# Exchanging rotary partners by DMA copies between partitions in place of a TensorE permutation

**Profiler page.** One profiled execution on the slowest core, in us unless ns is written; L12 is line 12 of the kernel. 1 busy time (PEld: TensorE's weight loads), 2 busy tenths in 40 slices (PEclk: granted clock), 3 DMA queues, 4 the chain that ended last, 5 costly groups with the idle time before them and its releaser, 6 DMA issues.

```text
span 1233.1 us, 18530 instructions
## 1 busy us (share of the span) xinstructions
PE 1165.1 (94%) x6868; PEld 815.7 (66%) x6868; DVE 575.6 (47%) x1022; ACT 367.3 (30%) x673; POOL 85.0 (7%) x74
## 2 busy tenths in 40 slices
PE   4999999999979999999979999999999799999996
PEld 3987988888964444444459989888889744444443
DVE  3487866454543322222254878654445442422223
ACT  4445452332431111111044544532324411111111
POOL 3130110000000000000013201100000000000000
PEclk9999999999989999999999999999999899999999
DMA  9793332216668699999567532332157876999991
GB/s 290 217 313 138 115 133 95 104 69 229 265 292 355 241 407 424 425 423 427 212 233 235 167 137 92 133 118 104 69 191 260 335 289 261 406 426 426 426 424 49
DMA packets 82428, 306.78 MB, mean 249 GB/s; under 512 B 22608, under 2 KB 32912, under 8 KB 69168
## 3 DMA queue, kind: packets, MB, share of 16 engines
q1 hardware_dynamic: 81072, 303.37, 63.7%
q0 software_dynamic: 992, 1.35, 0.6%
q10 hardware_dynamic: 288, 1.05, 0.2%
HBM read 305.33 MB, written 2.95 MB: 250 GB/s over the span
## 4 chain that ended last, share of the span: by engine, by line
PE 82%; DVE 7%; issue 4%; SPq 2%; DMA 2%; ACT 2%; DVEq 0%; ACTq 0%
PE bank L705 25%; PE bank L938 18%; PE bank L969 9%; PE bank L907 6%; PE bank L841 5%; PE bank L986 3%; PE bank L862 3%; PE bank L813 2%; DMA copies<-in_na_rpb 2%; SPq L459 2%; PE bank L758 2%; PE bank L778 1%; PE bank L867 1%; PE bank L754 1%; PE bank L943 1%
## 5 line engine op out<-in xcount | busy, mean ns | idle before, releaser
L1284 DVE TENSOR_TENSOR w_lo<-ring,w_hi 128x1024 fp32r<-128x1024 f32 x148 | 181.5, 1243 | 186.0 <-ACT w_hi L1047 184.6
L705 PE MATMUL bank<-xn_hi,w_hi 128*128 128x256 f32 x832 | 213.6, 294 | 9.0 <-DVE xn_lo L1304 9.0
L938 PE MATMUL bank<-ring,zone_p 128*64 128x512 f32 x928 | 209.4, 594 | 2.1 <-DVE zone_p L1536 2.1
L1047 ACT ACTIVATE w_hi<-ring 128x1024 fp32r<-128x1024 f32 x148 | 153.9, 1057 | 184.5 <-PE bank L705 154.0
L705 PE MATMUL bank<-xn_lo,w_hi 128*128 128x256 f32 x832 | 206.4, 285 | 0.0
L705 PEld LDWEIGHTS bank<-xn_hi,w_hi 128*128 128x128 f32 x832 | 160.9, 193 | 12.6 <-DVE xn_lo L1304 9.6
L705 PEld LDWEIGHTS bank<-xn_lo,w_hi 128*128 128x128 f32 x832 | 161.3, 194 | 0.7
L938 PEld LDWEIGHTS bank<-ring,zone_p 128*64 128x64 f32 x928 | 69.3, 137 | 129.7 <-issue 129.7
L705 PE MATMUL bank<-xn_hi,w_lo 128*128 128x256 f32 x832 | 117.7, 285 | 0.0
L969 PE MATMUL bank<-ring,zone_t 128*64 128x512 f32 x512 | 113.4, 596 | 0.0
L705 PEld LDWEIGHTS bank<-xn_hi,w_lo 128*128 128x128 f32 x832 | 108.4, 194 | 0.0
(11 more groups left out here) (220 smaller groups left out, 1497.0 us busy)
## 6 DMA issues: line engine op xcount, KB each, us to landing
ring<-in_w SPq DMA_DIRECT2D x90, 2048.0 KB, 12.0
ring<-in_w_in SPq DMA_DIRECT2D x32, 2048.0 KB, 8.9
early<-in_w SPq DMA_DIRECT2D x6, 2048.0 KB, 9.6
ring<-in_w_o SPq DMA_DIRECT2D x8, 1024.0 KB, 8.7
ring<-in_w SPq DMA_DIRECT2D x6, 1024.0 KB, 6.1
ring<-in_w_pa SPq DMA_DIRECT2D x2, 2048.0 KB, 7.5
ring<-in_w_pb SPq DMA_DIRECT2D x2, 2048.0 KB, 7.5
zone_b<-copies SPq DMA_DIRECT2D x48, 64.0 KB, 2.8
```

Source lines behind the costliest of these rows:

```text
L705: last = pe.matmul(o, lhs, rhs, start=(first and k == ks[0] and w is w_h and x_ is xn_hi3), stop=(done and low == 1 and k == ks[-1]))
L938: last = pe.matmul(o[i * CAP:i * CAP + CAP, :], xgT[:, k, i * CAP:i * CAP + CAP], w[i][:, k, :], start=(k == 0), stop=(k == KD - 1))
L1047: nc.scalar.activation(part_of(w_hi, n, half), weights_of(n, half), ACT.Copy).then_inc(S["hi_s"], 1)
L1284: V.tensor_tensor(part_of(w_lo, n, half), weights_of(n, half), part_of(w_hi, n, half).bitcast(F32), ALU.subtract).then_inc(S["lo_v"], 1)
```

**Starting point.**

| | before |
|---|---|
| median of 3 runs (lowest to highest) | 1234.41 us (1233.43 to 1235.32) |
| the profiled execution's own time | 1234.85 us |
| its span in the trace | 1233.1 us |
| PE (TensorE) busy | 1165.1 us (94%) |
| DVE (VectorE) busy | 575.6 us (47%) |
| ACT (ScalarE) busy | 367.3 us (30%) |
| POOL (GpSimd) busy | 85.0 us (7%) |
| chain that ended last, share on PE | 82% |
| DMA, mean over the span | 249 GB/s |

**Computes.**

```python
def partial_rope(x, cos, sin):
    half = ROPE_DIM // 2                      # 8
    xr = x[..., :ROPE_DIM].astype(jnp.float32)
    x1, x2 = xr[..., :half], xr[..., half:]
    rot = jnp.concatenate([x1 * c - x2 * s, x2 * c + x1 * s], axis=-1).astype(x.dtype)
    return jnp.concatenate([rot, x[..., ROPE_DIM:]], axis=-1)
```

**Change tried.** After ScalarE's eviction of a rotary unit, SyncE starts four DMA copies of 8 partitions each from `pre` to a buffer of turned rows, of which there are two (`zone_c`, and the new `zone_r`). GpSimd's product with the cosines is now made in place in `pre`, after the copies have landed; VectorE multiplies the turned rows by the sines in place. The matmul, bank 6 in this use, and the permutation matrix (64 KB of the constants) are gone. SyncE walks TIMELINE as the other engines do, and a weight load is issued at the step that LOAD_AT names for it. The two buffers are set to zero, `zone_r` once and `zone_c` in each layer.

```diff
+def load_step(n):
+    m = BEFORE[n]
+    kind, b = ORDER[m]
+    if kind == "in":
+        return max(TIMELINE.index(next(s for s in TIMELINE if s[0] == "unit" and s[2] == LAST_UNIT[b])) - 1, 0)
+    return next(i for i, s in enumerate(TIMELINE) if s[0] == "branch" and s[2] == {"pa": 3, "pb": 7, "pc": 11}[kind])
+
+LOAD_AT = {n: load_step(n) for n in range(4, len(ORDER))}
+for _n in range(5, len(ORDER)):
+    LOAD_AT[_n] = max(LOAD_AT[_n], LOAD_AT[_n - 1])
...
+        turned_rows = [zone_c[:, :], zone_r[:, :]]
...
+            def swap_rows(l, u):
+                i = ROPE.index(u)
+                sp.wait_ge(S["unit_s"], l * N_UNITS + u + 1)
+                for at in (0, 8, DH, DH + 8):
+                    to = at + 8 if at % DH == 0 else at - 8
+                    sp.dma_start(turned_rows[i % 2][to:to + 8, :], pre[at:at + 8, u % 2, :]).then_inc(S[f"swap_in{i % 2}"], 16)
...
-                for n in range(4, len(ORDER)):
...
-                    wait_free(BEFORE[n], l)
-                    load(n, l)
+                n = 4
+                for at, (kind, _, u) in enumerate(TIMELINE):
+                    while n < len(ORDER) and LOAD_AT[n] <= at:
...
+                        wait_free(BEFORE[n], l)
+                        load(n, l)
+                        n += 1
+                    if kind == "swap":
+                        swap_rows(l, u)
...
                     if kind == "swap":
                         i = ROPE.index(n)
-                        pool.wait_ge(S["unit_s"], l * N_UNITS + n + 1)
-                        if i > 0:
-                            pool.wait_ge(S["rope_v"], l * len(ROPE) + i)
-                        nc.gpsimd.tensor_tensor(zone_c[:, :].rearrange("p (i t) -> p i t", i=2),
-                                                pre[:, n % 2, :].rearrange("p (i t) -> p i t", i=2),
-                                                cos2, ALU.mult).then_inc(S["cos_p"], 1)
+                        pool.wait_ge(S[f"swap_in{i % 2}"], (l * (len(ROPE) // 2) + i // 2 + 1) * 4 * 16)
+                        x2 = pre[:, n % 2, :].rearrange("p (i t) -> p i t", i=2)
+                        nc.gpsimd.tensor_tensor(x2, x2, cos2, ALU.mult).then_inc(S["cos_p"], 1)
...
-                    elif kind == "swap":
-                        i = ROPE.index(n)
-                        pe.wait_ge(S["unit_s"], l * N_UNITS + n + 1)
-                        if i > 0:
-                            pe.wait_ge(S["rope_v"], l * len(ROPE) + i)
-                        pe.matmul(bank[6][:, :], swap, pre[:, n % 2, :], start=True, stop=True).then_inc(S["swap_pe"], 1)
...
-                        dve.wait_ge(S["swap_pe"], l * len(ROPE) + i + 1)
+                        dve.wait_ge(S[f"swap_in{i % 2}"], (l * (len(ROPE) // 2) + i // 2 + 1) * 4 * 16)
+
+                        x2 = pre[:, n % 2, :].rearrange("p (i t) -> p i t", i=2)
+                        c2 = turned_rows[i % 2].rearrange("p (i t) -> p i t", i=2)
+                        chain(V.tensor_tensor(c2, c2, sin2, ALU.mult))
                         dve.wait_ge(S["cos_p"], l * len(ROPE) + i + 1)
-
-                        o2 = bank[6][:, :].rearrange("p (i t) -> p i t", i=2)
-                        x2 = pre[:, n % 2, :].rearrange("p (i t) -> p i t", i=2)
-                        c2 = zone_c[:, :].rearrange("p (i t) -> p i t", i=2)
-                        chain(V.tensor_tensor(x2, o2, sin2, ALU.mult))
```

More of the change, by code:

```diff
@@ L67 @@
 N_LOADS = 11
-C_IDENT, C_SWAP, C_COS, C_SIN = 0, 128, 256, 512
-C_IOTA, C_W16, C_THR, C_EIDX, C_JROW, C_LINIT = 768, 896, 912, 944, 976, 984
-C_KEEP = 988
+C_IDENT, C_COS, C_SIN = 0, 128, 384
+C_IOTA, C_W16, C_THR, C_EIDX, C_JROW, C_LINIT = 640, 768, 784, 816, 848, 856
+C_KEEP = 860
 C_TRI, C_IDB, C_ONE, C_MASKA = C_KEEP, C_KEEP + 128, C_KEEP + 256, C_KEEP + 384
@@ L91, in constants @@
         if d < 2 * half:
-            partner = q + half if d < half else q - half
-            c[partner, C_SWAP + q] = 1.0
             c[q, C_COS:C_COS + T] = cos[d % half]
@@ L277, in build @@
         cur = sb("cur", N_CUR)
-        sm = sb("sm", 640)
+        sm = sb("sm", 536)
+        zone_r = sb("zone_r", 512)
         nexp = sb("nexp", 16, I32)
@@ L309, in build @@
         fin = zone_p[:, 0:D]
+        turned_rows = [zone_c[:, :], zone_r[:, :]]
         pre = zone_s[:, :].rearrange("p (s n) -> p s n", s=2)
         ident = cf[:, C_IDENT:C_IDENT + P]
-        swap = cf[:, C_SWAP:C_SWAP + P]
         cos2 = cf[:, C_COS:C_COS + T].unsqueeze(1).broadcast_to([P, 2, T])
@@ L357, in build @@
         asg = sb("asg", 32, BF16)[:, :].rearrange("p (t e) -> p t e", t=TT)
-        assert at[0] <= 640, at[0]
+        assert at[0] <= 536, at[0]
         copies = nc.dram_tensor("copies", (GRID_W, DEPTH * A_HEADS * RPB), F32).ap()
@@ L369, in build @@
             sq std_s xh_v turned x_hi_s x_lo_v sq2 ss_v rstd_v xh_s turned_h hT_in_s
-            hi_s lo_v v_pe half_pe unit_pe unit_s swap_pe cos_p rope_v vstep bias_p
+            hi_s lo_v v_pe half_pe unit_pe unit_s swap_in0 swap_in1 cos_p rope_v vstep bias_p
             score_pe scoreA_v max_v exp_s prob_v turn_pe turn_v pv_pe y_s yb_p inv_v msq_s ms_pe std_b
@@ L499, in _ @@
                     bias_loads(l, pair)
-                for n in range(4, len(ORDER)):
[L501 to L508, removed]
-                    wait_free(BEFORE[n], l)
-                    load(n, l)
+                n = 4
+                for at, (kind, _, u) in enumerate(TIMELINE):
+                    while n < len(ORDER) and LOAD_AT[n] <= at:
+                        if n == 8:
+                            sp.wait_ge(S["scoreA_v"], l * A_HEADS + 2)
+                            bias_loads(l, 3)
+                        if n == AT["wo", 0]:
+                            sp.wait_ge(S["pv_pe"], l * 12 + 12)
+                            for early_n in (1, 2):
+                                load_early(early_n, l)
+                        wait_free(BEFORE[n], l)
[3 more added lines that the diff above has]
+                        swap_rows(l, u)
                 sp.wait_ge(S["unit_pe"], l * N_UNITS + N_UNITS)
@@ L1051, in load_table @@
                 nc.scalar.activation(unused, eps1, f)
-            act.wait_ge(S["setup_v"], 4)
+            act.wait_ge(S["setup_v"], 5)
             load_table(ACT.Sqrt)
@@ L1273, in _ @@
             V.memset(zero32, 0.0).then_inc(S["setup_v"], 1)
+            V.memset(zone_r[:, :], 0.0).then_inc(S["setup_v"], 1)
             V.memset(eps1, NORM_EPS).then_inc(S["setup_v"], 1)
@@ L1307, in _ @@
                 split_lo(1, l)
+                chain(V.memset(zone_c[:, :], 0.0))
                 for kind, br, n in TIMELINE:
```

**Effect.** Run time went up by 0.81%.

The kernel after took 1244.41 us (median of 4 runs, 1243.21 to 1246.58), the kernel before 1234.87 us beside it: a ratio of 1.0081, 95% interval 1.0063 to 1.0098. It is slower by 10 us, where 1220 us was forecast.

The account below looks back on a forecast made before the run. The prediction took TensorE to set the pace where the change acts. 1234.4 us less 17.2 us for 20 permutations plus 2.5 us for collisions gave 1219.7, say 1220 us, with 1214 to 1233 us as the range.

Parts of the forecast that it names:

- a few collisions of copies with weight loads: Rotary units whose copies queue behind a 2 MB weight load: some five, 0.5 us each, giving 2.5 us back.
- As the stream is nearly without gaps, these should come off the end.: TensorE's stream: 20 permutations of 0.86 us removed should shorten the kernel by 17.2 us.
- VectorE's lead of two units: VectorE prepares weights two units ahead, which in the usual case hides the exchange of 2.8 + 1.4 us.
- the forecast 2.8 us: Landing time taken for an exchange's copies in the usual case, from loads of 64 KB.
- a delay of VectorE's addition: In rotary units, GpSimd's cosine product, 1.4 us, follows the copies and delays VectorE's addition; usually hidden.
- The strongest way to the other side: SyncE holds weight loads, VectorE waits for copies; TensorE waits over 1 us at each of 20 units: 1240 us; slower 0.11.

**Why the prediction was wrong.**

The prediction was a gain of 17.2 us (20 permutations of 0.86 us each off TensorE), less 2.5 us for a few collisions of copies with weight loads. Measured was a loss of 10 us.

**The main cause has two halves: most of the gain was never there, and two new waits of VectorE's cost more than what was.** In us, by the ratios to the kernel before times 1235 us (each is uncertain by about 2 us): the kernel after stands at +10.0. With two of the four weight loads ahead of the first exchange issued later, it stands at +1.1. With GpSimd's cosine products left out as well, at -5.1. So the burst of loads ahead of the first exchange cost 8.9 us (some 6.9 us in layer 1, where the first unit's copies landed late, and 1.6 us in layer 2, where a mask addition met VectorE), GpSimd's products at their new time cost 6.2 us, and at most some 5.1 us of the 17.2 us came.

**The step that failed first: "As the stream is nearly without gaps, these should come off the end."** TensorE was busy 69.14 of 70 us, but for the most part it was full because the permutations filled its waits, not because it set the pace. With the permutations alone left out of the kernel before, the five distances between the evictions of units 12 to 17 of layer 1 stayed within 0.08 us (7.98, 8.97, 10.04, 10.03 and 7.93 us), and TensorE waited up to 1.04 us for VectorE's last softmax product. In layer 2 of that run the whole stretch of rotary steps up to the first gate fell by 2.2 us, from 126.78 to 124.60 us, so both layers together give an estimated 4.4 us. Conversely, with 20 matmuls of the permutation's shape put back into the kernel after it took 5.2 us more, not 17.2. In the softmax steps the round is VectorE's and ScalarE's: two weight splits (2.35 us), the rotary products and sums (2.1 us), the copy of turned probabilities, two maxima, four exponentials on ScalarE, and the products that the next transposes wait for, each behind the one before. The windows of the kernel before had it, in shorter slices than the one the prediction used:

```profile
70.00:80.00 10.00, 10.00 (x75) 9.22 (x74) 9.19 (x18) 4.59 (x13) 1.29 (x1) 1.00 1.06 378
80.00:90.00 10.00, 10.00 (x73) 8.46 (x73) 9.22 (x16) 4.29 (x11) 3.59 (x2) 1.00 0.88 242
90.00:100.00 10.00, 9.26 (x52) 7.03 (x52) 9.26 (x17) 4.83 (x12) 1.42 (x2) 1.00 0.14 39
100.00:110.00 10.00, 9.88 (x49) 7.16 (x48) 9.26 (x18) 5.79 (x13) 0.31 (x1) 1.00 0.51 191
```

The third pair of numbers is VectorE: 9.2 us of every 10, while the 70 us average showed 57.33 of 70, which reads like room. An engine that works 9.2 of 10 us in its program order, and waits for ScalarE in the rest, can set the pace although TensorE is at 10 of 10; that it did so is shown by the distances that stayed without the permutations. From the last rotary unit to the first gate the permutation was worth what was forecast: 29.29 us became 28.43 us, 0.86 us, once in each layer. Another 1.24 us in layer 2 came off between the fourth and the fifth rotary unit, where two value units without a permutation of their own lie in between.

**The size of a collision was wrong.** The prediction said five collisions of 0.5 us each, reckoned with one weight load ahead of the copies (8.9 + 2.8 + 1.4 = 13.1 us), and let VectorE's lead of two units hide nearly all. The mechanism was right; of the 13.1 us, 11.7 us were for the landing, which took 14.1 us, behind four loads and not one. What it cost was far off: VectorE works in program order, so during its wait its copy of branch A's probabilities stood still too, on which TensorE waits within the same step and with no lead. TensorE stood for 7.00 us, to 88.21 us, and its mean granted clock was 0.52 from 86 to 92 us. One collision did this; splitting the burst took the wait to 0.5 us and, with what it gave in layer 2, the total back by 8.9 us. The half clock began within the stand, and in the two profiled runs with the burst split there was none at this place; other runs have such stretches elsewhere, so that the one caused the other is inferred. The later exchanges landed some 4.1 us after the first of their four issues (126.59 to 130.67 us), more than the forecast 2.8 us, as one issue takes SyncE 0.62 us, and that was hidden.

**GpSimd's product was priced as a delay of VectorE's addition, 1.4 us and hidden.** Its real price was on other operations of VectorE. In the kernel before it mostly ran while VectorE read PSUM (from 140.64 us the copy and the maxima), and these kept their 0.69 and 0.68 us. The sign was there, though: a sum of two SBUF tiles took VectorE 1.91 us in place of 0.68 us beside GpSimd's mask addition at 85.09 us of the kernel before. Behind the copies it ran beside the tail of branch B's softmax, where a two-column operation took 0.98 us in place of 0.23 us, right ahead of TensorE's transposes. Leaving the products out gave 4.9 us in the kernel after, and 6.2 us with the burst split. The change also turned VectorE's first rotary product from one that reads PSUM into one that reads only SBUF, and moved the mask addition of the last pair of branch A's heads onto it, because its loads now wait in SyncE's order behind an exchange: 2.63 us in place of 0.68 us, in layer 2.

**What held.** The strongest way to the other side was named: SyncE's order and VectorE behind late copies, 1240 us. It was given too small a chance, and thought to need 1 us at each of 20 units, where one place with no lead and one engine's neighbour were enough.

**What to carry to other kernels.**

A stream without gaps says that an engine is full, not that it sets the pace: before work is taken off it, look up in each step where the input of its next instruction ends, and subtract only what stands after that. Slice the window as finely as the program's steps, because an average over 70 us hid an engine that was full in 40 of them.

When a small transfer replaces an on-chip operation, ask what stands ahead of it in its queue at the worst place, and what the waiting engine has behind it in its own order; hold large prefetches back until the small transfer is issued. And an operation that moves in time on GpSimd meets other operations of VectorE, so its new neighbours belong in the sum.

**What the runs showed of the hardware that was not expected.**

- VectorE was held by GpSimd until GpSimd's operation ended, in some operations on SBUF alone: 2.63 us for 0.68 us (GpSimd ran from 711.26 to 714.09 us, VectorE's product ended at 714.64 us), 0.98 us for 0.23 us (GpSimd's end 131.96 us, VectorE's 131.98 us). Operations that read PSUM were not held, nor was a maximum over one SBUF tile (0.69 us at 697.08 us of the kernel before, within a mask addition). The Trainium skill says so in "SBUF — State Buffer", section "Who interferes with whom": a VectorE instruction with two SBUF inputs contends with a GpSimd instruction that reads SBUF. The traces agree. The same section counts tensor_scalar, which has one tile as its input, among the operations that can contend; the two-column one was held here, also with a constant as its scalar (0.53 us for 0.17 us at 139.41 us of the kernel after).
- Copies of 16 KB took 14.1 us from the first issue behind four loads of 2 MB in the same queue, 4.3 us with only two, issued 10.9 us earlier, and 8.2 us from another engine's queue with the same four ahead. One of the issues held SyncE for 3.44 us, where 0.62 us is usual. The Trainium skill, "DMA: Bandwidth & Descriptors", section "Issuing engines are not separate DMA queues", says that transfers issued by different engines run on the same 16 DMA engines and interleave there. The 8.2 us agree with that: the loads were still felt. It also says that issuing from several engines saves only the issuing engine's time; here the four issues took 3.27 us in place of 5.52 us, but the landing came 5.9 us sooner, so more than that was saved.
